# The last norm of tokens 0 to 287: from rows to channels on partitions

**Profile.** The page is one execution under the profiler, slowest core; times in us unless marked ns, Lnnn a source line. Parts: engine busy times, 40 slices in busy tenths (PEclk is TensorE's granted clock), DMA queues, the critical chain, the costliest instruction groups (busy, mean ns, idle before and its releaser), DMA issues.

```text
span 2237.5 us, 38354 instructions
## 1 busy us (share of the span) xinstructions
PE 2218.7 (99%) x16387; PEld 2176.0 (97%) x16387; DVE 1712.6 (77%) x1303; ACT 1029.9 (46%) x990; POOL 216.7 (10%) x269
## 2 busy tenths in 40 slices
...
GB/s 303 226 212 172 180 218 165 180 271 158 137 94 158 181 259 235 186 230 187 158 161 174 181 165 152 204 260 216 210 240 242 163 238 247 198 168 296 228 212 180
DMA packets 119349, 450.12 MB, mean 201 GB/s; under 512 B 14016, under 2 KB 38248, under 8 KB 80688
## 3 DMA queue, kind: packets, MB, share of 16 engines
...
## 4 chain that ended last, share of the span: by engine, by line
PE 91%; DVE 4%; ACT 2%; DMA 1%; issue 1%; ACTq 0%; DVEq 0%
PE psum L2989 58%; PE psum L2731 19%; PE psum L2959 5%; PE psum L514 4%; DMA raw<-in_w_down 1%; PE psum L2934 1%; PE psum L2800 1%; PE psum L2884 1%; DVE w_lo L2089 1%; PE psum L2900 1%; DVE x_e_lo L2229 1%; PE psum L3151 0%; PE psum L2751 0%; ACT w_hi L1462 0%; DVE w_lo L2216 0%
## 5 line engine op out<-in xcount | busy, mean ns | idle before, releaser
L2989 PE MATMUL psum<-x_e_hi,w_hi 128*128 128x288 f32 x1600 | 474.3, 296 | 1.5 <-DVE w_lo L2089 1.3
L2989 PE MATMUL psum<-x_e_hi,w_lo 128*128 128x288 f32 x1600 | 474.2, 296 | 0.0
L2989 PE MATMUL psum<-x_e_lo,w_hi 128*128 128x288 f32 x1600 | 466.7, 292 | 0.0
L2989 PE MATMUL psum<-x_b_hi,w_hi 128*128 128x288 f32 x1536 | 455.3, 296 | 1.3 <-DVE w_lo L2095 0.8
L2989 PE MATMUL psum<-x_b_hi,w_lo 128*128 128x288 f32 x1536 | 455.3, 296 | 0.0
L2989 PE MATMUL psum<-x_b_lo,w_hi 128*128 128x288 f32 x1536 | 447.9, 292 | 0.0
L2989 PEld LDWEIGHTS psum<-x_e_lo,w_hi 128*128 128x128 f32 x1600 | 304.8, 191 | 0.0
L2989 PEld LDWEIGHTS psum<-x_e_hi,w_hi 128*128 128x128 f32 x1600 | 300.7, 188 | 2.7 <-DVE w_lo L2089 2.6
L2989 PEld LDWEIGHTS psum<-x_e_hi,w_lo 128*128 128x128 f32 x1600 | 300.0, 187 | 0.0
L2989 PEld LDWEIGHTS psum<-x_b_lo,w_hi 128*128 128x128 f32 x1536 | 292.8, 191 | 0.1
L2989 PEld LDWEIGHTS psum<-x_b_hi,w_hi 128*128 128x128 f32 x1536 | 288.6, 188 | 2.3 <-issue 1.9
...
## 6 DMA issues: line engine op xcount, KB each, us to landing
...
h_scratch<-c_tile ACTq DMA_DIRECT2D x48, 288.0 KB, 2.1
down_scratch<-c_tile POOLq DMA_DIRECT2D x45, 288.0 KB, 4.7
```

The source lines that it names most:

```text
L2989: mm = pe.matmul(PS[:, bank, 0:HALF], w, x[:, k, :], start=(k + n == 0), stop=(k == UK - 1 and n == 2))
```

**Starting point.**

| what | us |
|---|---|
| median of 3 runs (2238.55 to 2240.42) | 2239.44 |
| the profiled execution | 2239.29 |
| its span | 2237.5 |
| busy: PE 2218.7, DVE 1712.6, ACT 1029.9, POOL 216.7 | |
| last product of the last unit ends at | 2215.45 |
| last copy on ACT ends at about | 2231.84 |

**Computes.**

```python
hdn = jnp.square(jax.nn.relu(jnp.einsum('btd,df->btf', x, w_up)))
return _layer_norm(ALPHA * x + jnp.einsum('btf,fd->btd', hdn, w_down), ln2_g, ln2_b)
# _layer_norm: mu = mean(x), var = mean((x - mu)^2) over the channels,
#              (x - mu) * rsqrt(var + 1e-5) * g + b
```

**Change tried.**

- Half 0 is no longer transposed: `STEPS` has eight steps (half 1), all in units 0 and 1. Y0 stays with channels on partitions, and goes out in that layout (`y_first`, put in order on the host with the other outputs' reshapes); half 1 goes out as `y_rest`.
- An early mean: the sum over the first four tiles that are ready (4, 5, 8, 9) is folded by POOL and multiplied by `ones` on PE. `y0_shifted` on DVE takes this mean from the twelve tiles that are there by then and from the four of part 0; tiles that come later are added to shifted partial sums.
- ACT squares the shifted tiles (`y0_square`), POOL adds up the tiles and the squares (`total`, `squares`), DVE folds the last ones, PE sums over partitions with `ones`. From that come NDELTA (minus the rest of the mean), VAR0, SD0 and RS0 on ACT and DVE. DVE and POOL add NDELTA and multiply by RS0, ACT applies gain and bias per channel (G2, B2), SP stores two tiles at a time in `OUT_ORDER`.
- The subtraction that gives F4F's lower part moves from DVE (`factor_rest`) to POOL. The loads of gain and bias move from POOL's queue to SP's, behind `weights_e(4)`, with one load more (`ln2_columns`).

The diff, cut to its core (removed lines of the old sequences are left out, eight leading spaces too):

```diff
-STEPS = [(1, u) for u in range(8)] + [(0, u) for u in (2, 4, 6, 0, 1, 3, 5, 7)]
-AFTER = (((0,), (1,)), ((2,), (3, 4)), ((5,), (6,)), ((7,), (8,)), ((9,), (10,)), ((11,), (12,)), ((13,), (14,)))
+STEPS = [(1, u) for u in range(8)]
+AFTER = (((0, 1), (2, 3)), ((4, 5), (6, 7)))
+EARLY = ((4, 6), (8, 10))
+OUT_ORDER = (0, 2, 12, 4, 6, 14, 8, 10)
+N_EARLY = 4 * 128
...
+SD0, RS0, DSQ, VAR0, NDELTA = (HB10_F[:, k, :] for k in range(2, 7))
+SUM0, DSUM = CQ
...
+        if v == 4:
+            sp.wait_ge(combo, I_COMBO + 4 * su + 8)
+            sp.dma_start(GR[:, :], ln2_g.to_broadcast([128, D])).then_inc(gb_in, 16)
+            sp.dma_start(BR[:, :], ln2_b.to_broadcast([128, D])).then_inc(gb_in, 16)
+            for q in range(4):
+                p, c = slice(32 * q, 32 * q + 32), slice(QC4 * q, QC4 * q + QC4)
+                sp.dma_start(GQ[p, :], ln2_g[:, c].to_broadcast([32, QC4])).then_inc(gb_in, 16)
+                sp.dma_start(BQ[p, :], ln2_b[:, c].to_broadcast([32, QC4])).then_inc(gb_in, 16)
+            sp.dma_start(last[:, 16:48], ln2_columns.rearrange("p n k -> p (n k)")).then_inc(gb_in, 16)
     sp.wait_ge(row_y, 1)
+    sp.dma_start(y_rest[0:128, :], ROWS_1[:, 0, :]).then_inc(out_rows, 16)
+    sp.wait_ge(rows_c, 8 + 4)
+    sp.dma_start(y_rest[128:256, :], ROWS_1[:, 1, :]).then_inc(out_rows, 16)
+    for n, k in enumerate(OUT_ORDER):
+        sp.wait_ge(l2_out, OUT_2 + 2 * n + 2)
+        sp.dma_start(y_first[:, k:k + 2, :], Y0[:, k:k + 2, :]).then_inc(out_rows, 16)
+    sp.wait_ge(out_rows, 16 * 10 + STORED)
...
+    def y0_square(k, n, *ready):
+        for s, count in ready:
+            act.wait_ge(s, count)
+        act.activation(SQ0[:, k:k + n, :], Y0[:, k:k + n, :], ACT.Square).then_inc(l2_sq, 1)
     for v in range(7):
+        if v == 4:
             rstd_diagonal(1, 2)
             row_centred(1, 2, 2)
+        for s in AFTER[v][0] if v < 2 else ():
             rows_copy(s)
         if v < 5:
             hi_e(v + 2)
+        for s in AFTER[v][1] if v < 2 else ():
             rows_copy(s)
+        if v == 2:
+            y0_square(4, 2, (l2_d, D_2 + 1))
+        elif v == 3:
             row_sds(1, 1)
+            y0_square(8, 2, (l2_d, D_2 + 2))
+            y0_square(12, 2, (l2_d, D_2 + 3))
+        elif v == 4:
+            y0_square(0, 4, (l2_d, D_2 + 4))
+            y0_square(6, 2, (d_ev[0], 1 + 5), (d_ev[1], 1 + 5))
+        elif v == 5:
+            y0_square(10, 2, (d_ev[0], 1 + 6), (d_ev[1], 1 + 6))
+        elif v == 6:
+            y0_square(14, 1, (d_ev[0], 1 + 7))
+            y0_square(15, 1, (d_ev[1], 1 + 7))
+    act.wait_ge(l2_mm, MM_2 + 2)
+    act.activation(NDELTA, PS[:, 5, 0:HALF], ACT.Copy, scale=-1.0 / D).then_inc(l2_n, 1)
+    act.wait_ge(l2_n, N_2 + 1)
+    act.activation(DSQ, NDELTA, ACT.Square).then_inc(l2_n, 1)
+    act.wait_ge(l2_var, VAR_2 + 1)
+    act.activation(SD0, VAR0, ACT.Sqrt, bias=eps[:, :]).then_inc(l2_sd, 1)
     for c in range(4):
+        tile_copy(c)
+    for k in OUT_ORDER:
+        act.wait_ge(*((l2_zp, ZP_2 + 1 + (k - 12) // 2) if k >= 12 else (l2_z, Z_2 + 1 + k // 4)))
+        for t in range(k, k + 2):
+            act.activation(Y0[:, t, :], Y0[:, t, :], ACT.Identity, bias=B2[:, t:t + 1], scale=G2[:, t:t + 1]).then_inc(l2_out, 1)
...
-            factor_rest(F4F, HE1, 7 * su + 14)
...
+    def add_y0(v, m):
         i, b = P_E[v]
+        dve.wait_ge(*((unit_done, N_E + v + 3) if m else (d_m0, v + 1)))
+        dve.wait_ge(y0_in[b], Y0_IN)
+        if v >= 4:
+            dve.wait_ge(l2_d, D_2 + v - 3)
+        at = Y0[:, tile_e(v) + m, :]
+        dve.tensor_tensor(at, at, PS[:, 2 * m + v % 2, 0:HALF], ALU.subtract if i else ALU.add).then_inc(d_ev[m], 1)
+    def y0_shifted(n, b):
+        dve.wait_ge(l2_mm, MM_2 + 1)
+        dve.wait_ge(y0_in[b], Y0_IN)
         for m in range(2):
+            dve.wait_ge(d_ev[m], 1 + (b if b else 4))
+        t = Y0[:, 4 * b:4 * b + 4, :]
+        dve.scalar_tensor_tensor(t, wide(PS[:, 4, 0:HALF]), -1.0 / N_EARLY, t, ALU.mult, ALU.add).then_inc(l2_d, 1)
+        dve.wait_ge(l2_d, D_2 + n)
+    def y0_centred(k, n, count):
+        t = Y0[:, k:k + n, :]
+        dve.tensor_tensor(t, t, NDELTA.unsqueeze(1).to_broadcast([128, n, HALF]), ALU.add).then_inc(l2_c, 1)
+    def y0_scaled(k, centred, n):
+        t = Y0[:, k:k + 4, :]
+        dve.wait_ge(l2_c, C_2 + centred)
+        dve.tensor_tensor(t, t, wide(RS0), ALU.mult).then_inc(l2_z, 1)
+    add_y0(0, 0)
+    add_y0(0, 1)
+    lo_e(2)
+    for s in range(4):
+        row_stats(s)
+    add_y0(1, 0)
+    add_y0(1, 1)
+    lo_e(3)
+    for s in range(4, 8):
+        row_stats(s)
     for n in range(2):
         rest_stats(1, n, 6 + n)
+    add_y0(2, 0)
+    add_y0(2, 1)
+    y0_shifted(1, 1)
+    lo_e(4)
     row_means(1, 1)
+    add_y0(3, 0)
+    y0_shifted(2, 2)
+    add_y0(3, 1)
+    lo_e(5)
+    y0_shifted(3, 3)
+    row_rstd(1, 1)
+    add_y0(4, 0)
+    y0_shifted(4, 0)
+    add_y0(4, 1)
     lo_e(6)
     dve.wait_ge(gb_in, GB_IN)
     gain(1, 0, slice(0, D))
+    add_y0(5, 0)
     shift(1, 1, 0, slice(0, D))
+    add_y0(5, 1)
     gain(1, 1, slice(0, D))
+    add_y0(6, 0)
+    dve.wait_ge(l2_part, PART_2 + 1)
+    chain(dve.tensor_tensor(DSUM[:, 0, :], DSUM[:, 0, :], DSUM[:, 1, :], ALU.add))
+    dve.wait_ge(d_ev[0], 1 + 7)
+    dve.tensor_tensor(DSUM[:, 0, :], DSUM[:, 0, :], Y0[:, 14, :], ALU.add).then_inc(l2_fold, 1)
+    dve.wait_ge(l2_part, PART_2 + 2)
+    chain(dve.tensor_tensor(SQ0[:, 4, :], SQ0[:, 4, :], SQ0[:, 5, :], ALU.add))
+    dve.wait_ge(l2_sq, SQ_2 + 7)
+    dve.tensor_tensor(SQ0[:, 4, :], SQ0[:, 4, :], SQ0[:, 14, :], ALU.add).then_inc(l2_fold, 1)
+    add_y0(6, 1)
+    dve.wait_ge(l2_n, N_2 + 1)
+    y0_centred(0, 4, 1)
+    dve.wait_ge(l2_n, N_2 + 2)
+    dve.wait_ge(l2_mm, MM_2 + 3)
+    dve.scalar_tensor_tensor(VAR0, PS[:, 6, 0:HALF], 1.0 / D, DSQ, ALU.mult, ALU.subtract).then_inc(l2_var, 1)
+    y0_centred(4, 1, 2)
+    dve.wait_ge(l2_sd, SD_2 + 1)
+    dve.reciprocal(RS0, SD0).then_inc(l2_rs, 1)
+    dve.wait_ge(l2_rs, RS_2 + 1)
+    y0_scaled(0, 1, 1)
+    y0_centred(5, 3, 3)
+    y0_scaled(4, 3, 2)
+    y0_centred(10, 2, 4)
+    dve.wait_ge(l2_cp, CP_2 + 3)
+    y0_scaled(8, 4, 3)
...
+    pool.wait_ge(f_hi, I_F + 7 * N_SUPER + 14)
+    pool.tensor_tensor(F4F[1][:, :, :], HE1[:, :, :], F4F[0][:, :, :].bitcast(F32), ALU.subtract).then_inc(f_lo, 1)
+    def arrived(v):
+        for m in range(2):
+            pool.wait_ge(d_ev[m], 1 + v + 1)
+    def added(out, a, b):
+        return pool.tensor_tensor(out, a, b, ALU.add)
+    def y0(k):
+        return Y0[:, k:k + 2, :]
+    squares = SQ0[:, 4:6, :]
+    total = DSUM[:, :, :]
+    arrived(1)
+    chain(added(SUM0[:, :, :], *(Y0[:, a:b, :] for a, b in EARLY)))
+    added(SUM0[:, 0, :], SUM0[:, 0, :], SUM0[:, 1, :]).then_inc(l2_sum, 1)
+    pool.wait_ge(l2_sq, SQ_2 + 2)
+    chain(added(squares, squares, SQ0[:, 8:10, :]))
+    pool.wait_ge(l2_sq, SQ_2 + 3)
+    chain(added(squares, squares, SQ0[:, 12:14, :]))
+    pool.wait_ge(l2_d, D_2 + 4)
+    chain(added(total, y0(12), y0(0)))
+    chain(added(total, total, y0(2)))
+    pool.wait_ge(l2_sq, SQ_2 + 4)
+    chain(added(squares, squares, SQ0[:, 0:2, :]))
+    chain(added(squares, squares, SQ0[:, 2:4, :]))
+    arrived(4)
+    chain(added(total, total, y0(6)))
+    pool.wait_ge(l2_sq, SQ_2 + 5)
+    chain(added(squares, squares, SQ0[:, 6:8, :]))
+    pool.wait_ge(gb_in, GB_IN)
+    pool.wait_ge(row_z, ROW_Z + 1)
+    chain(pool.tensor_tensor(ROWQ[:, :], ROWQ[:, :], GQ[:, :], ALU.mult))
+    arrived(5)
+    added(total, total, y0(10)).then_inc(l2_part, 1)
+    pool.wait_ge(l2_sq, SQ_2 + 6)
+    added(squares, squares, SQ0[:, 10:12, :]).then_inc(l2_part, 1)
+    chain(pool.tensor_tensor(ROWQ[:, :], ROWQ[:, :], BQ[:, :], ALU.add))
     for q in range(4):
+        pool.dma_start(y_rest[256:288, QC4 * q:QC4 * q + QC4], ROWQ[32 * q:32 * q + 32, :]).then_inc(out_rows_p, 16)
+    pool.wait_ge(l2_n, N_2 + 1)
+    for n, k in enumerate((12, 14, 8)):
+        pool.tensor_tensor(y0(k), y0(k), NDELTA.unsqueeze(1).to_broadcast([128, 2, HALF]), ALU.add).then_inc(l2_cp, 1)
+    pool.wait_ge(l2_rs, RS_2 + 1)
+    for n, k in enumerate((12, 14)):
+        pool.wait_ge(l2_cp, CP_2 + n + 1)
+        pool.tensor_tensor(y0(k), y0(k), RS0.unsqueeze(1).to_broadcast([128, 2, HALF]), ALU.mult).then_inc(l2_zp, 1)
...
+            if (v, m) == (2, 0):
+                pe.wait_ge(rows_c, 7)
+                pe.wait_ge(l2_sum, SUM_2 + 1)
+                pe.matmul(PS[:, 4, 0:HALF], ones[:, :], SUM0[:, 0, :], start=True, stop=True).then_inc(l2_mm, 1)
+    pe.wait_ge(l2_fold, FOLD_2 + 1)
+    pe.matmul(PS[:, 5, 0:HALF], ones[:, :], DSUM[:, 0, :], start=True, stop=False)
+    pe.wait_ge(d_ev[1], 1 + len(P_E))
+    pe.matmul(PS[:, 5, 0:HALF], ones[:, :], Y0[:, 15, :], start=False, stop=True).then_inc(l2_mm, 1)
+    pe.wait_ge(rows_c, 8)
+    pe.wait_ge(l2_fold, FOLD_2 + 2)
+    pe.matmul(PS[:, 6, 0:HALF], ones[:, :], SQ0[:, 4, :], start=True, stop=False)
```

(32 more changed lines are left out.)

130 lines of the change are left out of this document (29 added, 101 removed).

**Forecast.** PE, busy 99% of the span, and the tail behind its last product bound the kernel. Span 2237.5 +12.0 (PE's stream -3.4 + 0.9 stall, tail 22.1 -> 36.5) gives 2249.5, hence 2251.5 us; range 2241 to 2258.

**Effect.** Change in run time: +0.5%.

The changed kernel took 2251.80 us (median of five runs, 2248.74 to 2253.43) against 2239.44 us of the kernel before. The ratio is 1.005, its 95% interval 1.0036 to 1.0064: slower by about 0.5%, as forecast (2251.5). The profiled execution took 2250.78 us with a span of 2248.6; 2239.29 and 2237.5 were those of before. So 11.1 us of span have to be found.

What follows compares the result with a forecast made beforehand.

Steps and rivals of the forecast that it cites:

- PE's stream: PE up to its last product: six of fourteen transpose steps go, 3.9 us less, one product of about 0.5 us added.
- The stall ahead of the SUM0 product: PE after unit 1: lo_e(3) slips ahead of SUM0's second add, so PE waits up to 0.9 us.
- The one ahead of unit 6: PE before unit 6: lo_e(6) can find POOL inside an add and end at 2207.1, stalling PE 0.5 us.
- The F4F subtraction: Moved from DVE to POOL: 5.1 us, from 2168.1 to 2173.2; lo_e(2) then ends at 2175.5, in time.
- SP's queue: Eleven loads behind weights_e(4) and y0, 0.4 us each, 4.4 us in all; cost nothing, 1.4 us of cover for weights_e(5).
- The turns: POOL's 11.3 and DVE's 9.4 us of shared SBUF reads alternate from 2201.8: l2_part 1 at 2222.5, add_y0(6,1) at 2227.4.
- The tail: From add_y0(6,1) at 2227.4: statistics, centring, scaling, sixteen ACT passes and last DMA, with the span ending at 2249.5.
- The price that I had put on the clock: Tail, PE's eight bias and diagonal products: a lower clock after PE's pause costs 1.0 to 7.9 us, taken as 1.5.
- Rival 1: POOL and DVE read SBUF side by side without blocking: 2238.7 to 2241.5, no change; chance 0.17.
- Rival 2: POOL's and DVE's queues drain before PE, add_y0(6,1) follows its product at 2212.5: 2235.3, faster; chance 0.08.
- Rival 3: Loads at 212 GB/s: weights_e(5) lands at 2200.6, lo_e(5) 6.5 us later, everything behind shifts: 2258; chance 0.09.

Runs made afterwards that it cites:

- e1_psum_gains: Changed kernel with the second tensor of DVE's two gains and one shift read from PSUM instead of SBUF; 2245.21 us, ratio 1.0029.
- e4_loads_later: Changed kernel with the eleven gain and bias loads one unit later on SP's queue, behind weights_e(5) and y0 part 0; 2251.14 us, ratio 1.0053.
- e6_sub_on_dve: Changed kernel with the subtraction for F4F's lower part back on DVE; 2249.93 us, ratio 1.0044.
- e8_tail: Changed kernel with bias and diagonal products ahead of the sums' products, and all centring and scaling on DVE; 2249.80 us, ratio 1.0048.
- e7_moves_alone: Kernel before with only the F4F subtraction on POOL and the gain and bias loads on SP's queue behind weights_e(4); 2242.14 us, ratio 1.001.
- e2_short_gains: Changed kernel with DVE's two gains and one shift cut to one column each, inputs still in SBUF; 2245.67 us, ratio 1.0035.
- e5_reordered: e3_pe_squares with one gain behind add_y0(6,1), the shift behind y0_scaled(4), ROWQ's two instructions and squares' products in the tail; 2243.31 us, ratio 1.0014.
- e9_tail_alone: e5_reordered with all centring and scaling of the tail on DVE, tiles ordered as in e8_tail; 2240.27 us, ratio 1.0005.
- e3_pe_squares: Changed kernel without POOL's six adds of squares and DVE's fold of them; PE sums the squares in sixteen products; 2243.81 us, ratio 1.0021.

**Why the prediction was right.**

- **PE's stream.** Predicted end of the last product 2213.0, measured 2214.0. The stall ahead of the SUM0 product (0.9) came as written. The one ahead of unit 6 has the predicted size (0.5), but the 2213.0 did not hold it, and its reason was another: I had put it on a POOL add in which lo_e(6) gets caught, and lo_e(6) took 2.41 us, hardly more than alone; it began late, because hi_e(6) ended at 2204.9 and not at 2203.3. In the traces in which part 0 of y0 was in time (`e1_psum_gains`, `e4_loads_later`, `e6_sub_on_dve`, `e8_tail`) this stall is missing. The `ones` product has 0.72 us in its row, where I had worked out 0.5.
- **The F4F subtraction.** Predicted 5.1 us from 2168.1 to 2173.2, and lo_e(2) until 2175.5; the trace has 5.17 us from 2168.22, lo_e(2) until 2175.5.
- **SP's queue.** This term was mis-sized. The eleven issues ran from 2177.0 to 2183.5, 0.42 to 0.98 us each, 6.5 us instead of 4.4. weights_e(5) went out at 2183.5 instead of 2183.1; part 0 of y0 landed 11.47 us after its issue, and DVE idled 1.30 us for it. I had looked at the weights alone and not at the part of y0 behind them. "Cost nothing" was wrong by some 1.2 us at add_y0(6,1), by the comparison under `e4_loads_later`; in the old order the same loads stop PE for 3.1 us (`e7_moves_alone`).
- **The turns.** l2_part 1 was predicted for 2222.5, and POOL's last add before it ends at 2223.15. So close a hit is in part luck, since two errors cancel. The start was late: y0_shifted(4,0) ended at 2203.4 and not at 2201.8, mostly for the wait for part 0, and nine POOL instructions lie in the stretch, not eight, because the add of tiles 12 and 13's squares came at 2202.21 instead of before 2201.8; eight adds at 1.43 and the multiply at 1.26 make 12.7 us. The turns were cheaper: DVE's instructions made POOL's four adds about 7.8 us longer (1.9 + 3.9 + 1.9), not by all of their 9.4, since an add and the DVE instruction before it took 3.43 us together and not 1.43 + 2.35. add_y0(6,1): predicted 2227.4, measured 2227.02. That these are turns and not DVE's load is what `e1_psum_gains` and `e2_short_gains` show: medians 6.6 and 6.1 us lower by taking away the shared reads, or all but one column, of which 5.7 us lie in the stretch itself in both traces.
- **The tail.** Predicted 22.1 us from add_y0(6,1), measured 21.6. Each `ones` pair took 1.33 us at the lower clock where I had 0.5; the statistics still came about on time (y0_centred(0,4) 2229.33 for 2228.5; scaled(4) ended at 2240.7 for 2241.3). The price that I had put on the clock, 1.5 us on the eight row products, was wrong in its place: those ran at full clock (3.43 and 3.45 us), and what it costs is on the `ones` pairs, about 0.6 us each. The path at the very end was another as well: ACT's sixteen passes ran without a pause from 2237.7, behind the tile copies, so PE's row products, begun at 2230.1 and not at 2229.0, set the end, and not y0_scaled(4). The two lie within 0.2 us of each other (the sixth pass ends near 2240.9, y0_scaled(4) at 2240.7), so the time came out alike.
- **The rivals.** Rival 1 (no blocking) falls with `e1_psum_gains`. Rival 2 (add_y0(6,1) right behind its product) is what `e5_reordered` and `e9_tail_alone` reach only with the squares on PE and two row instructions moved; even then the end is at 2240.3, not at 2235.3, since PE's stream gets no shorter (below) and the moved work has to be done in the tail. Rival 3 does not hold in the changed kernel: in its trace PE never waits for hi_e(5) or the weights.

So the 12 us, in medians: some 8.0 for the adds of squares on POOL, their fold on DVE and the turns that they take (`e3_pe_squares`), some 3.5 more for the rest of the turns, first ahead of add_y0(6,1) and then in the tail (2243.8 to 2240.3, by `e5_reordered` and `e9_tail_alone` together), and 1 us, within the noise, that is left. By the traces, counted from the first transposes, the same three parts are 5.4, 3.9 and 1.8 us. What is turns with the three row instructions alone is the 5.7 us of `e1_psum_gains` and `e2_short_gains`.

The transposes that were saved are really gone from PE, but in `e9_tail_alone` its last product comes no earlier, 50.7 us behind the first transposes, as in the kernel before. The SUM0 product and two waits on POOL's and DVE's work take back nearly all of the 3.9 us:
```profile
PE psum L3079 <- DVE w_lo L2432: 1.9, 1, 1.9
PE psum L3256 <- POOL c_tile L2785: 1.0, 1, 1.0
```
Behind it, the norm's own chain of sum, mean, variance, root, reciprocal, centring, scaling and sixteen passes, with the two moved row instructions in it, took 23.8 us, against 22.05 us of tail before.

What stays open: whether the shift and gain of the rows could be placed so that the tail has the 20.2 us of `e8_tail` and the last sum still follows its product, and whether lo_e(6) could be kept out of the turns; no run tried either.
